# A modulation matmul block moved behind the transposes and the value product of its softmax step

**Profile.** The page is one execution under the profiler, slowest core; times in us unless marked ns, Lnnn a source line. Parts: engine busy times, 40 slices in busy tenths (PEclk is TensorE's granted clock), DMA queues, the critical chain, the costliest instruction groups (busy, mean ns, idle before and its releaser), DMA issues.

```text
span 2024.1 us, 23007 instructions
## 1 busy us (share of the span) xinstructions
PE 1768.8 (87%) x8823; PEld 993.0 (49%) x8824; DVE 599.0 (30%) x1103; ACT 396.7 (20%) x791; POOL 64.6 (3%) x78
## 2 busy tenths in 40 slices
PE   4898889999987988889799976679998699999984
PEld 1774667888864854775244432223334244444321
DVE  1555764333325646662120020211001020000125
ACT  1333523233313333322010010010001010000101
POOL 1010010000000100001000000000000000000001
PEclk8898899999997998879999996779999699999997
DMA  9235433333343354155976679994556953334573
GB/s 333 86 132 181 159 102 125 125 125 125 125 146 104 125 189 158 63 187 192 390 292 248 230 267 390 394 389 176 212 192 244 390 185 140 141 138 151 168 290 136
DMA packets 198815, 401.96 MB, mean 199 GB/s; under 512 B 10888, under 2 KB 51848, under 8 KB 198704
## 3 DMA queue, kind: packets, MB, share of 16 engines
q1 hardware_dynamic: 195712, 390.64, 53.9%
q0 software_dynamic: 2992, 9.77, 1.4%
HBM read 397.48 MB, written 2.88 MB: 198 GB/s over the span
## 4 chain that ended last, share of the span: by engine, by line
PE 76%; DMA 8%; DVE 6%; SPq 5%; issue 3%; ACT 2%; POOL 0%; ACTq 0%; DVEq 0%; POOLq 0%
PE ps L1564 25%; PE ps L1874 15%; PE ps L1918 8%; PE ps L1879 5%; PE ps L1885 4%; SPq L531 3%; DMA d_ring<-in_w_moe_up 3%; PE ps L1834 3%; PE ps L1507 2%; PE ps L1925 2%; DMA qkv<-in_w_moe_up 2%; PE ps L1656 2%; PE ps L1931 1%; SPq L537 1%; PE ps L1621 1%
## 5 line engine op out<-in xcount | busy, mean ns | idle before, releaser
L1426 DVE TENSOR_TENSOR cst<-cst,ps 128x256 f32<-128x256 f32 (+2 forms) x92 | 34.0, 370 | 802.7 <-ACT cst L904 802.7
L1564 PE MATMUL ps<-d_ring_parts,scratch_parts 128*128 128x512 f32 (+1 forms) x444 | 173.6, 391 | 10.6 <-issue 5.0
L1874 PE MATMUL ps<-gu_ring,hT 128*128 128x512 f32 x384 | 172.6, 594 | 0.0
L911 ACT ACTIVATE cst<-ps 128x256 f32<-128x256 f32 (+1 forms) x92 | 31.8, 346 | 628.7 <-PE ps L1901 628.7
L1564 PE MATMUL ps<-gu_ring_parts,scratch_parts 128*128 128x512 f32 (+1 forms) x336 | 129.9, 387 | 0.0
L1564 PE MATMUL ps<-d_ring_parts,hT_parts 128*128 128x512 f32 (+1 forms) x312 | 120.2, 385 | 0.0
L1885 PE MATMUL ps<-gu_ring,hT 128*32 128x256 f32 x960 | 76.3, 464 | 43.0 <-DMA gu_ring<-in_w_moe_up 32.1
L1874 PEld LDWEIGHTS ps<-gu_ring,hT 128*128 128x128 f32 x384 | 70.7, 190 | 83.9 <-issue 83.9
L1564 PE MATMUL ps<-gu_ring_parts,o_parts 128*128 128x512 f32 x264 | 104.7, 397 | 0.0
L1564 PEld LDWEIGHTS ps<-d_ring_parts,scratch_parts 128*128 128x128 f32 x444 | 85.0, 192 | 30.4 <-issue 5.8
L904 ACT ACTIVATE cst<-ps 128x256 f32<-128x256 f32 (+2 forms) x92 | 31.8, 346 | 304.5 <-PE ps L1874 156.7
(11 more groups left out here) (289 smaller groups left out, 2613.5 us busy)
## 6 DMA issues: line engine op xcount, KB each, us to landing
gu_ring<-in_w_ada SPq DMA_DIRECT2D x48, 1024.0 KB, 7.5
gu_ring<-in_w_moe_gate SPq DMA_DIRECT2D x96, 512.0 KB, 8.0
gu_ring<-in_w_moe_up SPq DMA_DIRECT2D x96, 512.0 KB, 9.3
gu_ring<-in_w_moe_down SPq DMA_DIRECT2D x96, 512.0 KB, 7.5
d_ring<-in_w_moe_gate SPq DMA_DIRECT2D x48, 512.0 KB, 9.8
d_ring<-in_w_moe_up SPq DMA_DIRECT2D x48, 512.0 KB, 10.7
d_ring<-in_w_moe_down SPq DMA_DIRECT2D x48, 512.0 KB, 8.1
gu_ring<-in_w_in SPq DMA_DIRECT2D x16, 1024.0 KB, 7.3
```

What stands on the lines that cost most here:

```text
L1426: dve.tensor_tensor(hid_e[0:rows, k % 2, 0:f], hid_e[0:rows, k % 2, 0:f], ps[0:rows, 6 + k % 2, f:2 * f], ALU.mult).then_inc(hid_ready, 1 ...
L1564: ins = pe.matmul(out, a, w, start=(start and n == 0), stop=(stop and n == 2))
L1874: ins = pe.matmul(ps[:, bank, :].rearrange("p (a f) -> p a f", a=2), hT[:, kc, P * g:P * g + P], wt[:, :, FC * h:FC * h + FC], start=st, s ...
```

**Starting point.**

- median of 3 runs: 2023.08 us (2014.76 to 2025.86)
- the profiled execution: 2025.86 us
- its span: 2024.1 us
- TensorE matmul busy: 1768.8 us, 87%
- VectorE busy: 599.0 us, 30%
- ScalarE busy: 396.7 us, 20%
- softmax loop of layer 0, 145 to 249 us: TensorE busy 90.04 us, VectorE 62.61, ScalarE 45.63, granted clock 0.87

**Reference program.**

```python
def ada_modulation(cond, w_ada, b_ada):
    m = jax.nn.silu(cond) @ w_ada + b_ada          # 1024 -> 6 * 1024, for c and for c_ctx
    return jnp.split(m[..., None, :], 6, axis=-1)

for l in range(DEPTH):
    p_sh1, p_sc1, p_g1, p_sh2, p_sc2, p_g2 = ada_modulation(c_ctx, w_ada[l], b_ada[l])
    s_sh1, s_sc1, s_g1, s_sh2, s_sc2, s_g2 = ada_modulation(c, w_ada[l], b_ada[l])
    hp = xp * (1 + p_sc1) + p_sh1                  # shift and scale ahead of the projections
    ...
    mix_p = mixer_output(a_q, a_k, a_v, b_q, b_k, b_v, lam, lam_init, diff_subln[l], w_out[l])
    xp = layer_norm(DEEPNORM_ALPHA * xp + p_g1 * mix_p, ln_gain[l, 0], ln_bias[l, 0])
    hp = xp * (1 + p_sc2) + p_sh2
    ffn_p = channel_mixer(l, hp, ...)              # dense in layer 0, top-2-of-8 experts in layer 1
    xp = layer_norm(DEEPNORM_ALPHA * xp + p_g2 * ffn_p, ln_gain[l, 1], ln_bias[l, 1])
    # the same for the latent tokens, whose attention also sees 128 cached keys
```

**Modification.** The call of `ada_rows` goes from between `scores` and `turn_p` to behind `weigh_v` of the same step. Nothing else differs; the lists of the other engines stay as they are.

```diff
@@ -1707,15 +1707,15 @@
                 pe.wait_ge(qt_copied, NGROUPS * (l + 1))
                 scores(l, 0)
                 for v in range(UNITS + 2):
-                    q, r = divmod(v, 3)
                     if v + 1 < UNITS:
                         scores(l, v + 1)
-                    if q < 8 and r == 1:
-                        ada_rows(l, 4 + q, k0 + 9 + q)
                     if 1 <= v <= UNITS:
                         turn_p(l, v - 1)
                     if v >= 2:
                         weigh_v(l, v - 2)
+                    q, r = divmod(v, 3)
+                    if q < 8 and r == 1:
+                        ada_rows(l, 4 + q, k0 + 9 + q)
                     if q < 8 and r == 2:
                         for k in EXPAND_OF[4 + q][:1]:
                             ada_expand(l, k)
```

**Forecast.** The prediction took the softmax loops' chain of waits to run mostly on TensorE. Waits of 1 us, less 4 at the loops' ends and 2 in the first periods, made -5 us, to 2018 us, between 2009 and 2026.

**Outcome.** New time over old: 1.0056, so slower.

The kernel after the change takes 2028.65 us (median of 9 runs, 2025.75 to 2033.36) against 2016.03 us of the kernel before in the same rounds (9 runs, 2012.33 to 2025.86): a ratio of 1.0056, 95% interval 1.0042 to 1.0069. By the medians it is 12.6 us slower, by the interval of the ratio 8 to 14 us; 5 us faster was forecast. In the rounds of the experiments the kernel before had medians of 2020.32 us (29 runs) and 2019.5 us (23 runs). The profiled execution took 2032.43 us.

A forecast was written before the change was run, and what follows sets the result against it.

The forecast's parts named there:

- the middle of the loop: Middle of both softmax loops: TensorE has a backlog, so the moved block and its neighbours change places; sum about 0.
- New waits of the transposes for VectorE's combination: Softmax loops: transposes, now due before the block, may wait for the combination where TensorE's clock is full; 1 us over both.
- 1 us saved per loop in the first steps: First periods of each softmax loop, where the expansion waits for ScalarE's row copy: perhaps 1 us saved per loop.
- 4 us saved at the loops' ends: Loop ends: VectorE's split starts up to 2.71 us earlier, TensorE fills the hole with the block; 2 us saved per loop.
- The strongest way to the other side: Softmax loops: transposes wait before most blocks, holes keep the clock low; up to 11 us lost, 2034 us; slower 0.06.

**Why the prediction was wrong.**

The forecast was 2018 us, 5 us less than the 2023.08 us known then. Measured in the same rounds were 12.6 us more than before, ratio 1.0056. The step that failed is the one on the middle of the loop, where the moved block and its neighbours were to change places at no cost.

The main cause is TensorE's granted clock, which falls to its half level more often in the new order. Between the scores of unit 9 and those of unit 21 of a loop's 24 units TensorE's idle time is the same, 5.96 us in both orders. The stretch takes 56.9 and 57.1 us after the change at a mean clock of 0.82; in two traces of the kernel before it took 52.2 and 54.2 us at 0.90 and 0.87, and 49.5 us twice at 0.97. At a mean clock of 0.82, half clock ruled for 2 x (1 - 0.82) x 56.9 = 20.5 us, and at 0.97 for about 3 us. With two matmuls of unused result added in the hole of every third step the clock stayed at 1.00; the new order then took 50.2 us for this stretch, and the whole kernel 2022.46 us, against 2021.08 us for the old order with the same filling. The clock of all runs agrees: over the whole kernel the mean granted clock was 0.913 to 0.921 in the 24 runs of the new order (0.918 in the mean), and 0.917 to 0.931 in the 52 runs of the kernel before in the rounds of the experiments (0.923). As an estimate, 0.005 of 2020 us is 10 us.

Point by point:

- *The middle of the loop: the block and its neighbours change places, sum about 0.* This step failed. It counted matmuls and holes, and in these it was right: instructions and idle time did not change. It took the durations as fixed. In six traced loops with the old order up to unit 21 (four of the kernel before, two with only the last block moved) the stretch of units 9 to 21 took 49.5 us three times and 52.2, 54.2 and 55.5 us in the others, 51.8 us in the mean. In four loops with the new order in it (two of the changed kernel, two with only blocks 3 to 6 moved) it took 56.9 to 57.5 us. That is 5.3 us per loop.
- *New waits of the transposes for VectorE's combination, 1 us for both loops.* Such waits came, but larger, and in the first steps. Behind the scores of units 2, 5 and 8 holes of 0.35, 1.29 and 0.89 us stood ahead of the transposes in the first loop; less the 0.14 us that stood ahead of a block before, that is 2.4 us per loop. The third of these holes ended with a copy of VectorE and not with the combination.
- *1 us saved per loop in the first steps, where the expansion waited for ScalarE's copy of a row.* The holes ahead of the expansion went, 0.80 us in the first loop and 0.87 us in the second. Together with the new waits and the clock (0.88 instead of 0.93 in most loops before), the stretch of units 2 to 9 took 27.8 us and not 26.0, the mean of the six loops: a loss of 1.8 us per loop in place of a gain of 1.
- *4 us saved at the loops' ends, where VectorE was to start earlier and TensorE to fill its hole with the block.* The size was right, the stated way only in part. VectorE's first split of a weight began 4.6 us behind the scores of unit 23 and not 6.9, and the hole of 2.00 us ahead of the last transposes was gone. From the last scores to the transposes of the output the loops took 15.5 and 15.6 us instead of 17.5 to 17.9, and with the last block alone moved the kernel took 0.9979 (0.9959 to 0.9999) of the time before, 4 us less. But a hole of 2.25 us came ahead of the last values, so TensorE's idle time fell by only 0.4 us against one trace of before and 1.3 us against the other; the rest is busy time at a higher clock (0.90 instead of 0.77 to 0.82), which the forecast did not count on.
- *The strongest way to the other side* was waits ahead of most blocks together with a clock held low, for 2034 us. The time came out near it, mostly by the second half of it. The prediction knew what a block costs at half clock, 1.42 us more; it did not count that transposes, values and scores take about twice as long as well (2.45 us instead of 1.29 for the values), and it gave a kernel slower by over 0.5% 6 in 100.
- *The trace of before as the base.* That execution stood 10 us above the median of its rounds, its loops at 105.1 and 103.8 us; a second trace, 10 us below the median of its own rounds, had 98.9 and 99.0. One trace could not show how far the clock of one order varies.

The terms per loop, 5.3 + 1.8 - 2.1, make 5.0 us, so 10 us for both, within the 8 to 14 us of the interval; what is left to 12.6 us was not followed up (the stage behind the loops took 1193.8 us after, 1191.1 and 1189.2 before). The split between the terms is less sure, as it rests on few loops. With only blocks 3 to 6 moved the kernel lost 4.9 us (ratio 1.0024, 1.0005 to 1.0042), where the middle's term for two loops is 10.6. With only the first three moved it lost 6.1 us (1.003, 1.0011 to 1.0048), where the first steps' term is 3.6, and its mean granted clock over 12 runs was 0.923, as before. So the new waits have a share in the loss besides the clock.

Why the clock falls oftener stays open. Take one hole that both orders have, 1.16 us ahead of the transposes behind the scores of unit 16. In all four loops with the blocks there moved it was followed by half clock; in eight loops with the old order at this place it was in three (one with only the last block moved, two with only the first three moved), and in none of the four of the kernel before. What changed around it is that the block came 5.1 us of transposes, values and scores (at full clock) behind the hole, where it had been 3.0 us behind it. That this is what lowers the clock was not isolated: matmuls in places other than the holes were not tried. On the price, the Trainium skill, page "TensorE: Matmul & The Clock Gate", section Terms, puts the penalty of throttled time at that time multiplied by one minus the clock's share. By it, an estimate, the 17 us more at half clock would cost 8.5 us; the traces show 57.0 - 49.5 = 7.5 us, close to it.

**What to carry to other kernels.**

A change that only reorders work on TensorE can cost time in a stretch whose idle time stays the same: compare busy time and granted clock of the same stretch, and do not read the durations of one trace as the instructions' own. Where TensorE's chain has holes of a microsecond between short matmuls, take two traces of the kernel before as the base, and price a stretch at either clock. A test that fills the holes with matmuls of unused result helps to tell the clock from the waits: here the loss of the new order went from 12.6 to 1.4 us by the medians, though work was added.

**What the runs showed of the hardware.**

Between units 9 and 21 the granted clock fell to its half level (1.2 of 2.4 GHz) though no hole there was longer than 1.82 us; with the holes filled by added matmuls it stayed at full speed there. In one execution of the kernel with only its last block moved, the same twelve units took 49.51 us in the first loop and 55.53 us in the second, with the same idle time of 6.0 us and a mean clock of 0.97 and 0.85. So the clock of this stretch can differ by 0.12 with the same order of instructions.
